# Where a token mixer's recurrence hosts another block's expert rows: dot rows first, value batches last

## What was changed

In a unit that emits outputs and hosts a job (the latent ones), `values` is false until all 256 dot rows are used: such a unit takes a dot row after each of the 14 steps of the inversion, 27 in all, and no batch. From the first unit that starts with all 256 rows done, `alone` is true: no dot rows, and batches at steps 2, 5, 8 and 11 of the inversion instead of 3 and 8, which with the three other hooks makes seven in a unit instead of five. They may then use the four buffers of the dot rows as well, eleven in all. Units that emit nothing (the context's, in layer 1) stay as they were.

```diff
--- before.py
+++ after.py
@@ -633,7 +633,7 @@
                 copied[q, g] = k.vec_step.sem, k.vec_step.count
             unit.between(q, dve)
             k.step_of(2 + q)
-            if q % 2 or not values_open(k):
+            if q % 2 or not unit.values or not values_open(k):
                 use_rows(k, dve, 1)
 
     @block.scalar
@@ -666,7 +666,7 @@
                         rhs = k.ident[h, h] if right is None else right[h, g, n, :]
                         mm = pe.matmul(product(q, g)[h, n, :], left[h, g, n, :], rhs, start=True, stop=True)
                 mm.then_inc(k.multiplied.up(), 1)
-            if q in (3, 8):
+            if unit.values and q in ((2, 5, 8, 11) if unit.alone else (3, 8)):
                 k.step_of(2 + q)
                 use_batches(k, pe, 1)
             if q == 9 and unit.following is not None:
@@ -807,6 +807,8 @@
     cols = 128 if emit else 64
     marks = {}
     expert_turn(k)
+    values = k.job is not None and (not emit or k.job.row == 2 * SLOTS)
+    alone = values and emit
     with k.stage() as block:
 
         turned_v, turned, lower = 0, (1 if sweep == 0 else 0), (3 if sweep == 0 else 2)
@@ -853,8 +855,9 @@
 
         @block.tensor
         def _(pe):
-            k.step_of(0)
-            use_batches(k, pe, 1)
+            if values:
+                k.step_of(0)
+                use_batches(k, pe, 1)
             if operands.first:
                 pe.wait_ge(k.act_step.sem, done["sigmoids"])
             if sweep == 0:
@@ -924,7 +927,7 @@
                                       masked(k.gram_mask[ways[i]][hh][:, 0:cols], 4), ALU.mult).then_inc(k.vec_step.up(), 1)
                 marks["G"] = k.vec_step.count
 
-        invert_pairs(k, block, names(Ld=b.Ld, LdT=b.LdT, NT=b.NT, E1=b.E1, E2=b.E2, E3=b.E3, X=b.X, TT=b.TT, following=following, marks=marks,
+        invert_pairs(k, block, names(Ld=b.Ld, LdT=b.LdT, NT=b.NT, E1=b.E1, E2=b.E2, E3=b.E3, X=b.X, TT=b.TT, following=following, marks=marks, values=values, alone=alone,
                                      ready=[marks["ready", 0], marks["ready", 1]],
                                      between=staticmethod(between)))
         k.phase()
@@ -1042,8 +1045,9 @@
                             h, at = half(hh), 64 * j
                             mm = pe.matmul(k.bank(2 * i + 1)[h, at:at + 64], b.TT[h, i, 2 * (c % 2) + j, :], R[h, i, j], start=True, stop=True)
                     mm.then_inc(k.multiplied.up(), 1)
-                k.step_of(18 + 2 * n)
-                use_batches(k, pe, 1)
+                if values:
+                    k.step_of(18 + 2 * n)
+                    use_batches(k, pe, 1)
                 for i in range(2):
                     c = chunk(i, n)
                     pe.wait_ge(k.act_step.sem, marks["U", n, i])
```

## What the kernel has to compute

```python
def rwkv_scan(decay, k, v, kk, a, r, s0, reverse):      # in the token mixer, both directions
    def step(S, inp):
        sa = einsum('bhvk,bhk->bhv', S, kk_t)
        S = S * w_t - sa[..., None] * (kk_t * a_t) + v_t[..., None] * k_t
        y = einsum('bhvk,bhk->bhv', S, r_t)
...
def peer(h, p):                                          # the expert layer, D = 1024
    # 8 heads x 16 best of 16384 experts = 128 experts for each token
    u   = take(p['peer_u'], eidx)                        # a row of 1024 for each token and expert
    act = gelu(einsum('td,thkd->thk', hc, u)) * gw       # dot rows
    v   = take(p['peer_v'], eidx)
    return einsum('thk,thkd->td', act, v)                # value rows
```

## Baseline

| | |
|---|---|
| time, median of 3 | 5559.71 us (5559.25 to 5560.21) |
| profiled execution | 5572.04 us, span 5570.3 us |
| PE / DVE / ACT / POOL busy | 66% / 46% / 19% / 30% of the span |
| dot rows, L1704, count and mean | 626 into the ring, 1224 ns |
| dot gathers, L1746 | 626, 1131 ns on POOL |
| mean HBM read rate | 200 GB/s |

### Its profile

How to read it: one execution, slowest core, us unless ns; L and a number is a source line. 1 busy time by engine, 2 the same in 40 slices (tenths; PEclk the granted TensorE clock), 3 DMA queues, 4 the chain that set the end, 5 groups by cost and what they waited for, 6 DMA issues and landing times. The chain is left out here.

```text
span 5570.3 us, 92049 instructions
## 1 busy us (share of the span) xinstructions
PE 3691.1 (66%) x37266; PEld 2806.2 (50%) x37266; DVE 2574.8 (46%) x5927; ACT 1032.0 (19%) x2636; POOL 1697.1 (30%) x1745
## 2 busy tenths in 40 slices
PE   7888875875766693666645788878200556566988
PEld 5677764764544462554421577767100114455777
DVE  2546636656666344686640124564899001332110
ACT  1124311122323111233200123431000000111110
POOL 0000000444774343356777100000377772000000
PEclk9899987987888796877868799998655777767999
DMA  6520034885996585678999432003599995101433
GB/s 262 196 91 3 3 106 168 306 306 198 329 321 228 199 310 186 221 244 275 328 377 409 172 121 69 3 10 102 191 387 405 405 409 216 45 17 42 136 114 124
DMA packets 299198, 1118.77 MB, mean 201 GB/s; under 512 B 33712, under 2 KB 39104, under 8 KB 290240
## 3 DMA queue, kind: packets, MB, share of 16 engines
q0 software_dynamic: 221184, 805.40, 39.2%
q1 hardware_dynamic: 77632, 307.95, 15.7%
HBM read 1112.18 MB, written 1.05 MB: 200 GB/s over the span
## 5 line engine op out<-in xcount | busy, mean ns | idle before, releaser
L1746 POOL DMA_INDIRECT ring<-in_peer_u,expert_number x626 | 708.3, 1131 | 1675.6 <-DVE expert_number L2049 1169.4
L167 PE MATMUL psum<-h,weight_ring 128*128 128x256 f32 x3904 | 869.7, 387 | 49.0 <-PEq L88 49.0
L1704 DVE CUSTOM_DVE_ANT_0 ring<-ring,tok 128x1024 f32<-128x1024 f32 x626 | 758.1, 1224 | 294.6 <-DMA ring<-in_peer_u,expert_number 280.5
L167 PEld LDWEIGHTS psum<-h,weight_ring 128*128 128x128 f32 x3904 | 757.9, 194 | 160.1 <-issue 51.2
L1729 PE MATMUL psum<-spare,picked 128*32 128x512 f32 x1728 | 304.6, 839 | 415.0 <-DMA spare<-in_peer_v,expert_turned 413.2
L1760 POOL DMA_INDIRECT spare<-in_peer_v,expert_turned x432 | 409.6, 948 | 116.3 <-issue 109.3
L1729 PEld LDWEIGHTS psum<-spare,picked 128*32 128x32 f32 x1728 | 65.6, 135 | 649.7 <-issue 649.7
L1895 DVE SCALAR_TENSOR_TENSOR x_tokens<-psum,gate,x_tokens 128x128 f32<-128x128 f32 x32 | 8.6, 344 | 568.8 <-PE psum L1884 568.8
L1986 PE MATMUL psum<-h,weight_ring 128*128 128x256 f32 x768 | 187.3, 400 | 43.3 <-DMA weight_ring<-in_w_q 28.6
L1393 PE MATMUL psum<-h,weight_ring 128*128 128x256 f32 x768 | 177.6, 394 | 28.0 <-PEq L88 23.4
L1986 PEld LDWEIGHTS psum<-h,weight_ring 128*128 128x128 f32 x768 | 151.2, 202 | 73.4 <-DMA weight_ring<-in_w_q 29.5
(11 more groups left out here) (553 smaller groups left out, 6847.7 us busy)
## 6 DMA issues: line engine op xcount, KB each, us to landing
weight_ring<-in_w_in SPq DMA_DIRECT2D x228, 512.0 KB, 3.6
ada_ring<-in_ada_w SPq DMA_DIRECT2D x34, 1024.0 KB, 9.5
weight_ring<-in_w_q SPq DMA_DIRECT2D x48, 512.0 KB, 5.0
weight_ring<-in_w_out SPq DMA_DIRECT2D x32, 512.0 KB, 3.6
weight_ring<-in_w_gate SPq DMA_DIRECT2D x32, 512.0 KB, 3.7
weight_ring<-in_w_mlp_in SPq DMA_DIRECT2D x32, 512.0 KB, 3.5
weight_ring<-in_w_mlp_out SPq DMA_DIRECT2D x8, 2048.0 KB, 8.5
ring<-in_ada_w SPq DMA_DIRECT2D x14, 1024.0 KB, 14.8
```

Source lines behind the costliest of these rows:

```text
L167: mm = pe.matmul(k.bank(slot, tokens), ring[:, slot, j * P:j * P + P], rhs(j), start=(j == 0), stop=(j == w.kt - 1))
L1704: dve.tensor_tensor_reduce(place.rows, place.rows, b.tok[:, tile, :], 1.0, 0.0, ALU.mult, ALU.add, b.dots[:, tile, slot:slot + 1]).then_in ...
L1746: pool.indirect_dma_start(place.rows, None, b.tables["u"], bass.IndirectOffsetOnAxis(ap=b.number[:, r:r + 1], axis=0)).then_inc(place.sem, 16)
```

## On the chip

Change in run time: +0.84%.

The changed kernel takes 5608.05 us (median of 10 runs, 5592.25 to 5627.78) against 5561.04 us for the kernel before (10 runs, 5542.60 to 5572.28): a ratio of 1.0084, 95% interval 1.0068 to 1.0101, so 38 to 56 us slower. The profiled execution took 5601.45 us, span 5599.7 us.

The account below looks back on a forecast made before the run. Transfers and a TensorE chain bound mixed units, VectorE the dot units; batches moved behind the sort lie on the path. 5559.7 - 59 (units) - 4 (second product) + 122 (17 more batches) = 5618 us, range 5590 to 5640.

Parts of the forecast that it names:

- the batches that leave the units are moved, not saved: Units: 37 batches become 21; 24 instead of 7 are left behind the sort, where 17 more cost 122 us.
- The price of a batch behind the sort: Behind the sort, a pair of batches takes 14.3 us from gather to gather, 7.2 us each.
- way to a faster kernel: Dot units at 52 us, value units at 43, the long batch run at 5.2 us each: some 5525 us; faster 0.05.
- Dot units: Five units without batches: 27 gathers, VectorE the bound at 52 us plus waits, 58 us each, about 35 us saved.
- the forecast's faster case: Dot units fall to 52 us, value units to 43, batch run at transfer pace: some 5525 us; faster 0.05.
- Value units: Last three units, seven batches each, two in flight: 52 us each, 159 with the weighing, 24 us saved.
- The cold wait of 25.4 us: Eighth unit before the change: loses 25.4 us because tile 1's first batch is gathered cold.
- The second product, one batch shorter: After the units, the second product takes only 3 batches because tile 0 closes at 32; about 4 us saved.
- That transfers set the pace of a mixed unit, together with a chain that the batches lengthen: Mixed unit of 65 us: 40 gathers, DMA busy 0.91; transfers set the pace with a chain TensorE's batches lengthen.

## Looking back

### Why the prediction was right

Forecast: 5618 us, range 5590 to 5640, slower with 0.9. Measured: 5608 us. The main cause of the measured outcome is the one forecast: the batches that leave the units are moved, not saved. Counted by their matmuls in the traces, the eight units take 21 batches instead of 37 and end up 71.2 us shorter, and 24 batches instead of 7 are left for the stretch behind the sort of the scores, which grows by 116.5 us, from 48.1 to 164.6, with VectorE and ScalarE all but idle. Leaving 16 of these 24 out, with all else as in the changed kernel, took 5500.5 us: 108 us less, and 1.0% below the kernel before, which does those 16 batches.

In what follows a dot unit takes dot rows and no batch, a value unit batches and no dot row, and a mixed unit both, as the first seven did before. The windows are of one profiled execution of each kernel.

- **The price of a batch behind the sort was right: 7.2 us forecast, 6.9 measured.** It was read from the old trace as a pair of batches from gather to gather, 14.3 us; 116.5 us / 17 batches is 6.9. Why it isn't less was left open in the forecast, whose way to a faster kernel used 5.2 us. Such a price can be had, but only with more in flight: with three batches in flight instead of two the same 24 took 121.9 us (5.1 each) and the kernel 5574.2 us, no slower than before within 0.3%.
- **Dot units were forecast at 58 us and measured 58.4 to 61.7.** The forecast had VectorE as their bound. In the second unit that fits: 51.9 us busy of 58.4, and 4.8 us of the rest spent waiting for gathers. But the fifth dot unit had only 20 rows left, so VectorE was busy 42.6 us, and it still took 59.8 us. About 3 us of that are the weighing at its end; for the rest VectorE waited for gathers (6.1 us) and for TensorE's products (some 7 us). So VectorE is not the only bound: other chains lie just below it, and fewer rows alone did not bring a unit near the 52 us of the forecast's faster case. Five dot units saved 35.4 us against a forecast 35, and the match is in part luck. The first unit before took 75.9 us: its first batch was cold too, and VectorE waited 15.38 us for the products behind it. It alone saved 15.5 us; the other four saved 5 us each, where the forecast had 7.

```profile
1348.03 0.69 DVE L836 TENSOR_TENSOR KR<-kk,E 128x512 f32<-128x512 f32 x1 [1.20 <-PEq L88]
...
1367.03 0.43 DVE L848 TENSOR_TENSOR Ld<-psum,constants 128x256 f32<-128x256 f32 x1 [15.38 <-PE psum L886]
```

(The timeline of DVE in the first unit of the kernel before; the bracket is the idle time and what ended it.)

- **Value units were forecast at 52 us with the weighing on top, 159 together; they took 148.2** (51.8, 50.3, 46.1). This term was too large by 11 us, and it is most of why 5618 lies above 5608. The cold wait of 25.4 us in the old eighth unit (the first batch of the second tile was gathered only when it was wanted) went, and the two extra batches cost little: with five hooks instead of seven in the three units, all eight together took 440.0 us instead of 449.2, about 1.5 us per batch.
- **The second product, one batch shorter, was to save 4 us; the stages between grew by 4.5 us instead.** The finish of tile 0, which stood at the end of the old seventh unit (1799 us), now falls among them (1926 us); I had not moved it in the sum. That it costs the missing 8.5 us is not shown: with the same code there, these stages took 270.2 us in the kernel with three batches in flight and 277.1 in the one without the 16 batches, more apart than the 4.5 us.
- **That transfers set the pace of a mixed unit, together with a chain that the batches lengthen, was right in part.** Mixed units that host 20 dot rows and three batches instead of five took 61.3 us instead of 65, with the DMA share at 0.80 instead of 0.91: a fifth fewer gathers saved 6% of the time, so transfers alone did not set it. How much the chain did was not measured. Of the 71.2 us saved in the units, 49.5 came from moving batches out, and 24.9 of these from the eighth unit with its cold wait; only 21.7 us came from giving a unit one kind of row. That kernel took 5631 us: the same 24 batches behind the sort (167.4 us), without those 21.7.

The forecast saved 12 us too little in the units, which puts it too high; it had the stages between 8.5 us too short and the run behind the sort 5.5 us too dear. Together it is 9 us too high by these windows, and 5618 lies 10 us above 5608. Errors of either sign cancel in part, so the closeness of the sum is luck in part too.

### What to carry to other kernels

Work that is hosted in gaps keeps its total: before removing a hook, count by the hooks where each unit of work will be done instead, and price it there by what bounds that place. Here 15 batches taken out of mixed units saved 3.3 us each on average, half of it one cold wait, and cost 6.9 us each where they ran alone. Where a tail of gathers can't be avoided, look at the depth first: a third batch in flight took it from 6.9 to 5.1 us a batch and won back 34 of the 47 us that the change lost. At that point GpSimd, which needs 5.05 us to issue four gathers, and the DMA engines were both all but fully busy, so a fourth batch in flight promises little; it was not run. And a bound on order (the second tile opens only after the first) makes such moves jump: with two hooks fewer in each of the three value units, all 32 batches of the second tile went past the sort at once.

### What the runs showed of the hardware

With two batches in flight (8 gathers of 512 KB) the DMA engines carried 303 GB/s, and with more in flight up to 410. This is the DMA view of the changed kernel in the stage that ends a later job, with 16 buffers and six windows (room for the picked weights of six batches), over 100 us:

```profile
DMA packets 11225, 40.92 MB, mean 409 GB/s; under 512 B 1247, under 2 KB 1247, under 8 KB 11221
```

and this the same view behind the sort, from 2070 to 2200 us:

```profile
DMA packets 10816, 39.42 MB, mean 303 GB/s; under 512 B 1202, under 2 KB 1202, under 8 KB 10813
```

With three batches in flight behind the sort it was 410 GB/s in 100 us of the steady part, as much as with 16 buffers, and 362 over the whole run with its start. The Trainium skill's page "DMA: Bandwidth & Descriptors", section "Specifications", names a fabric ceiling of 435 GB/s and about 358 GB/s from HBM for a core, which is half of what a stack gives to its two cores; its section "Measured (HBM→SBUF, 128 partitions, SWDGE, issued from GpSimd)" says that this half holds when both cores stream. This kernel runs on one core, and its 409 GB/s agree: above the half and below the ceiling.

TensorE's granted clock rose where I had not looked: in the second and third value unit it is 1.00, 2.4 GHz throughout, against 0.71 in the second dot unit and 0.87 in the second mixed unit of the kernel before. This has a price that the forecast didn't have: without batches, the matmuls that belong to the dot unit itself kept TensorE busy 43.2 us, while in the mixed unit they took 34.4 (46.53 less 12.15 of batches), for the same number of matmuls. How much of the unit's time that cost was not measured. Behind the sort the clock is 0.69, a mix of the two levels, 1.2 and 2.4 GHz. The timeline of PE there shows both:

```profile
2056.31 3.46 PE L1733 MATMUL psum<-ring,picked 128*32 128x512 f32 x16
2059.60 1.89 PE L1733 MATMUL psum<-more,picked 128*32 128x512 f32 x16
2070.03 3.43 PE L1733 MATMUL psum<-ring,picked 128*32 128x512 f32 x16 [8.53 <-POOL picked L1778]
```

After an idle wait of 8.5 us a batch takes 3.43 us, the one right behind a busy stretch 1.89. The Trainium skill's page "TensorE: Matmul & The Clock Gate", section "Part 1: The HAM clock gate", says that the idle default is the half rate and that activity releases it. The trace agrees. How much of the 6.9 us round trip is this slower matmul was not measured by itself: the three-deep run raised the clock (0.80) along with the transfers.
